# Weight split, root mean square and latent tiles in a two-model kernel: three local reorderings

### Which function is being tuned?

```python
# Fox attention, 16 heads of 64: q, k, v from one projection, a decay added to the logits
logits = einsum('bhqd,bhkd->bhqk', q_b, k) * scale + c_b[..., :, None] - c[..., None, :]
p = softmax(where(mask, logits, -inf)); out = einsum('bhqk,bhkd->bhqd', p, v)

# end of the scan: gate, then a root mean square over each of 2 groups of 256 channels
yg = (y * silu(z)).reshape(b, s, SSD_GROUPS, D_SSD // SSD_GROUPS)
yg = rmsnorm(yg, ones).reshape(b, s, D_SSD) * ssd_norm_w

# latent attention, 8 heads: 64 rows without rotation and 32 rotated rows to each head
q_nope = rmsnorm(q_nope, q_nope_norm_w); q_pe = rope(rmsnorm(q_pe, q_pe_norm_w), cos, sin)
k_nope = rmsnorm(k_nope, k_nope_norm_w); k_pe = rope(rmsnorm(k_pe, k_pe_norm_w), cos, sin)
q_full = concatenate([q_nope, q_pe]); k_full = concatenate([k_nope, broadcast(k_pe)])
```

### What was edited?

In the Fox attention the split of the next weights stands ahead of the staging of heads 0 and 1, on ScalarE and VectorE. In the scan the squares of each token's channels are summed into one column to a block of 128 tokens (squares as stationary side, one column of ones as moving side); root and reciprocal act on 128x4 values, and a diagonal matrix times ones spreads the result over the partitions again; the first two sums stand between heads 6 and 7. The packing of the latent query weights stands at the start of GpSimd's part of the scan, into other memory. In the latent stage VectorE writes a tile of two heads at once, into the even head's tile; ScalarE copies the odd head's 64 rows out of it, and copies the rotated rows of queries as well as keys (32 rows a head), which VectorE adds up for four heads at once.

```diff
@@ -1887,9 +1887,9 @@
     def scalar(self, e):
         m, nc = self.m, self.m.nc
         copy = lambda out, src: nc.scalar.activation(out, src, ACT.Copy)
+        self.ahead(e, 0, "scalar")
         self.stage_high(e, 0)
         self.stage_high(e, 1)
-        self.ahead(e, 0, "scalar")
         for s in range(self.heads):
             p = s // 2 + 1
             for t in range(ST):
@@ -1935,9 +1935,9 @@
             e.wait_ge(m.sem["pv_done"], m.at("pv_done", 2 * p + 2))
             copy(self.out(m, p), m.ps[:, 7, :]).then_inc(m.sem["o_taken"], 1)
+        self.ahead(e, 0, "vector")
         self.stage_low(e, 0)
         self.stage_low(e, 1)
-        self.ahead(e, 0, "vector")
         for s in range(self.heads):
             p = s // 2 + 1
             for t in range(ST):
@@ -2489,9 +2489,9 @@
-    def __init__(self, m, l):
+    def __init__(self, m, l, up):
         super().__init__(m)
-        self.l = l
+        self.l, self.up = l, up
         at = m.tile
         self.adt, self.acs, self.cmask = m.sg[0:MR, 0, 0, :], m.sg[0:MR, 0, 1, :], m.sg[0:MR, 1, 0, :]
         self.dt = m.sg[0:MR, 1, 1, :]
@@ -2578,15 +2578,27 @@
                     last = mm(ps[r:r + 64, bank, cs], self.st[c][:, hs], self.cth[h % 2][:, cs], start=False, stop=True)
             last.then_inc(m.sem["yh_done"], 1)
+        def sums(t):
+            e.wait_ge(m.sem["ysq_ready"], m.at("ysq_ready", t + 1))
+            for c in range(ST):
+                last = mm(ps[:, 2 + t // 2, c:c + 1], m.sq[:, t % 2, c * P:(c + 1) * P], m.ones[:, 0:1], start=t % 2 == 0 and c == 0, stop=True, skip_group_check=True)
+            last.then_inc(m.sem["ysq_used"], 1)
         spread(0)
         for h in range(MH):
             if h + 1 < MH:
                 spread(h + 1)
             out(h)
-        for t in range(4):
-            e.wait_ge(m.sem["ysq_ready"], m.at("ysq_ready", t + 1))
-            last = mm(ps[:, 2 + t // 2, :], m.ones[:], m.sq[:, t % 2, :], start=t % 2 == 0, stop=t % 2 == 1)
-            last.then_inc(m.sem["ysq_used"], 1)
+            if h == 6:
+                sums(0)
+                sums(1)
+        sums(2)
+        sums(3)
+        for g in range(2):
+            e.wait_ge(m.sem["yinv_ready"], m.at("yinv_ready", g + 1))
+            for c in range(ST):
+                last = mm(ps[:, g, c * P:(c + 1) * P], m.ones[:], m.diag[:, c, :], start=True, stop=True)
+            last.then_inc(m.sem["y_spread"], 1)
     def scalar(self, e):
         m, nc = self.m, self.m.nc
@@ -2602,6 +2614,16 @@
         act(self.cd, m.ps[:, 1, 0:32], ACT.Exp).then_inc(m.sem["cd_ready"], 1)
         e.wait_ge(m.sem["dec_arg"], m.at("dec_arg", 1))
         act(self.dec, self.dec, ACT.Exp).then_inc(m.sem["decay_ready"], 1)
+        def squares(t):
+            e.wait_ge(m.sem["y_gated"], m.at("y_gated", t + 1))
+            if due(t - 1):
+                e.wait_ge(m.sem["ysq_used"], m.at("ysq_used", t - 1))
+            act(m.sq[:, t % 2, :], self.y(t), ACT.Square).then_inc(m.sem["ysq_ready"], 1)
+        def std(g):
+            e.wait_ge(m.sem["ysq_used"], m.at("ysq_used", 2 * g + 2))
+            act(m.both[:, 4 * g:4 * g + 4], m.ps[:, 2 + g, 0:ST], ACT.Sqrt, bias=m.eps[:, 0:1], scale=1 / 256).then_inc(m.sem["ystd_ready"], 1)
         for h in range(MH):
             b = 6 if h % 2 else 0
             e.wait_ge(m.sem["bc_ready"], m.at("bc_ready", h + 1))
@@ -2614,18 +2636,18 @@
             for c in range(ST):
                 last = act(self.lh[h % 2][:, c * P:(c + 1) * P], m.ps[:, b + 1, c * P:(c + 1) * P], ACT.Exp, bias=self.nacs[:, 8 * c + h:8 * c + h + 1])
             last.then_inc(m.sem["l_ready"], 1)
-        for t in range(4):
-            e.wait_ge(m.sem["y_gated"], m.at("y_gated", t + 1))
-            if due(t - 1):
-                e.wait_ge(m.sem["ysq_used"], m.at("ysq_used", t - 1))
-            act(m.sq[:, t % 2, :], self.y(t), ACT.Square).then_inc(m.sem["ysq_ready"], 1)
-            if t % 2:
-                e.wait_ge(m.sem["ysq_used"], m.at("ysq_used", t + 1))
-                act(self.eh[t // 2], m.ps[:, 2 + t // 2, :], ACT.Sqrt, bias=m.eps[:, 0:1], scale=1 / 256).then_inc(m.sem["ystd_ready"], 1)
+            if h == 6:
+                squares(0)
+                squares(1)
+        squares(2)
+        std(0)
+        squares(3)
+        std(1)
     def gpsimd(self, e):
         m, nc = self.m, self.m.nc
         tt = nc.gpsimd.tensor_tensor
+        self.up.pack(e)
         for h in range(MH):
             g = h // 4
             e.wait_ge(m.sem["e_ready"], m.at("e_ready", h + 1))
@@ -2691,18 +2713,26 @@
             if h % 2 == 0 and h:
                 gate(h // 2 - 1)
         gate(3)
         for g in range(2):
             e.wait_ge(m.sem["ystd_ready"], m.at("ystd_ready", g + 1))
-            do(nc.vector.reciprocal(self.eh[g], self.eh[g]))
+            r = m.both[:, 4 * g:4 * g + 4]
+            do(nc.vector.reciprocal(r, r))
+            if g:
+                e.wait_ge(m.sem["y_spread"], m.at("y_spread", g))
+            for c in range(ST):
+                last = ts(m.diag[:, c, :], m.c("ident"), r[:, c:c + 1], None, ALU.mult)
+            last.then_inc(m.sem["yinv_ready"], 1)
+            e.wait_ge(m.sem["y_spread"], m.at("y_spread", g + 1))
             for t in (2 * g, 2 * g + 1):
-                last = stt(self.z(t), self.y(t), m.col("ssd_n", 4 * self.l + t), self.eh[g], ALU.mult, ALU.mult)
+                last = stt(self.z(t), self.y(t), m.col("ssd_n", 4 * self.l + t), m.ps[:, g, :], ALU.mult, ALU.mult)
         do(last)
     def end(self):
         finish(self.m, cb_done=2, bt_done=2, xt_done=ST, acs_ready=1, cb_ready=2, rows_turned=1, acsT_ready=1, last_spread=1,
                xdtd_ready=ST - 1, bt_ready2=2, st_ready=ST - 1, st_done=ST - 1, am_ready=MH, decay_ready=1, xdt_ready=ST, l_ready=MH,
                bc_ready=MH, bm_ready=MH, sc_ready=MH, cth_ready=MH, y_gated=4, yh_done=MH, ysq_ready=4, ysq_used=4,
-               a_ready=1, cd_ready=1, dec_arg=1, e_ready=MH, ystd_ready=2)
+               a_ready=1, cd_ready=1, dec_arg=1, e_ready=MH, ystd_ready=2, yinv_ready=2, y_spread=2)
 class LatentUp(Stage):
@@ -2717,7 +2747,7 @@
         self.raw = [m.lat[:, 3, :]] + [m.tile(37 + n) for n in range(1, self.N)]
         self.pe, self.turned = [m.tile(48 + i) for i in range(3)], [m.tile(51 + i) for i in range(3)]
         self.tok_v = m.tile(20, 4)
-        self.packed = m.arena[:, 51 * S:54 * S]
+        self.packed = m.arena[:, 24 * S:27 * S]
     @staticmethod
     def q(m, h):
@@ -2823,17 +2853,36 @@
             else:
                 e.wait_ge(m.chunk_done, self.c0 + 2)
             act(self.tok_v[:, t, :], m.ps[:, 4 + t % 2, :], ACT.Copy).then_inc(m.sem["lv_taken"], 1)
-        e.wait_ge(m.sem["key_turned"], m.at("key_turned", 1))
-        for h in range(MH):
-            last = act(self.k(m, h)[NOPE:QH, :], self.pe[0][0:ROPE, :], ACT.Copy)
-        m.acts(e, last)
-    def gpsimd(self, e):
+        def odd(n):
+            i, key = (n - 3) // 2, (n - 3) % 2
+            e.wait_ge(m.sem["normed"], m.at("normed", n + 1))
+            m.acts(e, act((self.k if key else self.q)(m, 2 * i + 1)[0:NOPE, :], m.tile(8 * key + 2 * i)[NOPE:P], ACT.Copy))
+        def turned(i, key):
+            e.wait_ge(m.sem["key_turned"], m.at("key_turned", 1 if key else 2 + i // 2))
+            for h in (2 * i, 2 * i + 1):
+                rows = 0 if key else ROPE * (h % 4)
+                last = act((self.k if key else self.q)(m, h)[NOPE:QH, :], self.pe[0 if key else 1 + h // 4][rows:rows + ROPE, :], ACT.Copy)
+            return last
+        for i in range(4):
+            odd(2 * i + 3)
+            odd(2 * i + 4)
+            turned(i, True)
+            if i:
+                turned(i - 1, False)
+        m.acts(e, turned(3, False))
+    def pack(self, e):
         m, nc = self.m, self.m.nc
         self.landed(e, 0, self.c0 % 2)
         src = m.w[self.c0 % 2][:, 0:1536].rearrange("p (a n) -> p a n", a=2 * MH)
         nc.gpsimd.tensor_copy(self.packed[:, 1024:1536].rearrange("p (a n) -> p a n", a=2 * MH), src[:, :, NOPE:QH]).then_inc(m.sem["packed"], 1)
         nc.gpsimd.tensor_copy(self.packed[:, 0:1024].rearrange("p (a n) -> p a n", a=2 * MH), src[:, :, 0:NOPE]).then_inc(m.sem["packed"], 1)
+    def gpsimd(self, e):
+        m, nc = self.m, self.m.nc
         for i in range(3):
             e.wait_ge(m.sem["rot_done"], m.at("rot_done", i + 1))
             nc.gpsimd.tensor_tensor(self.pe[i], self.pe[i], m.rope[:, 0, :], ALU.mult).then_inc(m.sem["cos_done"], 1)
@@ -2857,13 +2906,7 @@
         def add(i):
             e.wait_ge(m.sem["rot_taken"], m.at("rot_taken", i + 1))
             e.wait_ge(m.sem["cos_done"], m.at("cos_done", i + 1))
-            if i == 0:
-                tt(self.pe[0], self.pe[0], self.turned[0], ALU.add).then_inc(m.sem["key_turned"], 1)
-                return
-            for r in range(4):
-                rows = slice(ROPE * r, ROPE * r + ROPE)
```

(21 more changed lines are left out.)

### What did one profiled run look like?

One profiled execution on the slowest core, in us unless ns is written; L12 is line 12 of the kernel. 1 busy time (PEld: TensorE's weight loads), 2 busy tenths in 40 slices (PEclk: granted clock), 3 DMA queues, 4 the chain that ended last, 5 costly groups with the idle time before them and its releaser, 6 DMA issues. The chain is left out here.

```text
span 3878.0 us, 44362 instructions
## 1 busy us (share of the span) xinstructions
PE 3611.3 (93%) x16819; PEld 2825.1 (73%) x16819; DVE 2053.9 (53%) x2627; ACT 1078.7 (28%) x1480; POOL 1100.2 (28%) x835
## 2 busy tenths in 40 slices
PE   7999999979999979999899999986899999689999
PEld 6767888757788858887667888762688877267887
DVE  4556556784544475455456545665533356654334
ACT  3542221131312122223452121333322223332121
POOL 0645543700645236340554634012100000130000
PEclk9999999989999989999999999997999999899999
DMA  3215443123444334442214443200133331013332
GB/s 106 61 49 131 128 132 98 52 69 94 136 129 133 90 87 135 126 115 80 66 41 116 131 130 107 80 25 22 55 102 99 87 88 47 22 44 87 92 99 80
DMA packets 554575, 346.08 MB, mean 89 GB/s; under 512 B 33526, under 2 KB 535676, under 8 KB 554428
## 3 DMA queue, kind: packets, MB, share of 16 engines
q1 hardware_dynamic: 540604, 293.80, 27.0%
q0 software_dynamic: 13824, 50.34, 4.5%
HBM read 341.01 MB, written 3.08 MB: 89 GB/s over the span
## 5 line engine op out<-in xcount | busy, mean ns | idle before, releaser
L1241 PE MATMUL ps<-h_hi,w_hi 128*128 128x512 f32 x2880 | 1143.6, 397 | 44.6 <-DVE w_lo L1203 15.3
L1242 PE MATMUL ps<-h_lo,w_hi 128*128 128x512 f32 x2880 | 1126.4, 391 | 0.0
L1243 PE MATMUL ps<-h_hi,w_lo 128*128 128x512 f32 x2880 | 1125.6, 391 | 0.0
L1203 DVE TENSOR_TENSOR w_lo<-w,w_hi 128x2048 fp32r<-128x2048 f32 (+2 forms) x294 | 663.1, 2256 | 138.4 <-ACT w_hi L1196 136.1
L1196 ACT ACTIVATE w_hi<-w 128x2048 fp32r<-128x2048 f32 (+2 forms) x294 | 507.2, 1726 | 713.0 <-PE ps L1243 634.5
L1241 PEld LDWEIGHTS ps<-h_hi,w_hi 128*128 128x128 f32 x2880 | 544.6, 189 | 163.9 <-issue 39.8
L1243 PEld LDWEIGHTS ps<-h_hi,w_lo 128*128 128x128 f32 x2880 | 543.6, 189 | 115.3
L1242 PEld LDWEIGHTS ps<-h_lo,w_hi 128*128 128x128 f32 x2880 | 544.4, 189 | 107.4 <-issue 0.5
L1332 DVE TENSOR_TENSOR sg<-sg,ps 128x512 f32<-128x512 f32 x132 | 90.9, 689 | 718.7 <-ACT sg L1317 718.7
L1241 PE MATMUL ps<-a_hi,w_hi 128*128 128x512 f32 x1056 | 412.4, 391 | 2.6 <-DVE w_lo L1203 2.6
L1243 PE MATMUL ps<-a_hi,w_lo 128*128 128x512 f32 x1056 | 411.0, 389 | 0.0
(11 more groups left out here) (467 smaller groups left out, 3926.0 us busy)
## 6 DMA issues: line engine op xcount, KB each, us to landing
w<-in_ffn_w_gate_up SPq DMA_DIRECT2D x176, 512.0 KB
w<-in_w_ada POOLq DMA_DIRECT2D x96, 512.0 KB, 6.9
w<-in_ffn_w_down SPq DMA_DIRECT2D x64, 704.0 KB
w<-in_w_gate_up SPq DMA_DIRECT2D x88, 512.0 KB
w<-in_w_down SPq DMA_DIRECT2D x32, 704.0 KB
w<-in_fox_w_in SPq DMA_DIRECT2D x32, 512.0 KB
w<-in_w_in SPq DMA_DIRECT2D x14, 1024.0 KB
w<-in_fox_w_in SPq DMA_DIRECT2D x8, 1024.0 KB
```

Source lines behind the costliest of these rows:

```text
L1203: last = nc.vector.tensor_tensor(lo, raw, hi.bitcast(F32), ALU.subtract)
L1241: nc.tensor.matmul(out, hi, a[0][:, k, :], start=k == 0, stop=False)
L1242: nc.tensor.matmul(out, hi, a[1][:, k, :], start=False, stop=False)
L1243: return nc.tensor.matmul(out, lo, a[0][:, k, :], start=False, stop=k == kt - 1)
```

### How long did it take before?

| | us |
|---|---|
| median of 3 runs | 3875.01 |
| the profiled execution | 3879.85 |
| its span | 3878.0 |
| TensorE matmul busy | 3611.3 (93%) |
| VectorE busy | 2053.9 (53%) |
| ScalarE busy | 1078.7 (28%) |
| GpSimd busy | 1100.2 (28%) |
| stretch 2640 to 2680: TensorE busy, granted clock | 24.03 of 40, 0.75 |
| stretch 3360 to 3400: TensorE busy, granted clock | 19.97 of 40, 0.58 |

### What was predicted before the run?

TensorE is busy for 93% of the span, but at the three changed places it idles or runs short matmuls and another engine sets the time. Savings of 10 + 4 + 12.6 = 26.6 us gave 3848 us, range 3838 to 3861.

### Faster or slower?

Run time stayed within half a per cent, down by 0.27%.

The kernel after takes 3865.86 us, the median of 20 runs (3858.26 to 3873.62). The kernel before takes 3875.99 us over 20 runs (3873.09 to 3882.63). The ratio is 0.9973 with a 95% interval of 0.9967 to 0.998: 10.1 us faster, where 27 were forecast. The profiled executions differ by more, 3878.0 against 3865.1 us of span, because that of before lay 3.9 us above its median (3879.85 against 3875.99) and that of after 1.1 us (3866.93 against 3865.86).

The account below looks back on a forecast made before the run.

Parts of the forecast that it names:

- the weight split in Fox: Fox attention: splitting the next weights before the staging removes idle and slow first matmuls, 5 us a layer, 10 in all.
- the end of the scan: Scan end: cheaper reciprocals save 1 us, the packing copy gone 0.6 us, perhaps some slow clock; 2 us a layer, 4 in all.
- the latent tiles: Latent stage: full writes and adds on VectorE, copies on ScalarE; 6.3 us saved a layer, 12.6 in all.
- VectorE falling to about 12.5 us: Latent stage: one full write of 0.75 us a pair and one full add of 0.69 us leave VectorE about 12.5 us.
- ScalarE taking over: Latent stage: ScalarE, starting near 2658.6 with about 13.5 us, becomes the engine that ends it, at about 2672.5.
- The copies: Latent stage: 24 small ScalarE copies, priced from eight at 4.26 us; about 13.5 us with their waits.
- The waits: Latent stage: waits of ScalarE's copies, given 0.7 us within the chain of about 13.5 us.
- The wait that was to vanish: Fox: TensorE's 4.32 us wait for the weight split, counted as 4.3 us of idle a layer to be saved.
- the slow first matmuls: Fox: slow first matmuls behind the wait, counted as about 0.7 us a layer to be saved.
- the reciprocals and sums: Scan end: reciprocals of four columns replace two of 3.35 us, less scaling, spreads, waits and early sums; 1 us saved.
- the packing and the clock: Next stage's start: the packing copy TensorE waits for is gone, 0.6 us, and perhaps some slow clock of its first matmuls.
- a clock that stays up: Start of the stage behind the scan: perhaps some of the slow clock of its first matmuls goes; no separate size given.

### Why was the prediction too high?

The forecast was 26.6 us from three places, each twice: 5 us for the weight split in Fox, 2 for the end of the scan, 6.3 for the latent tiles. 10.1 us were measured. The direction held, the size did not.

**The main cause of the measured gain is the Fox split.** With the first weight split put ahead of the staging, and nothing else, the kernel took 3870.3 us against 3876.8: 6.5 of the 10.1 us, with an interval of 4 to 11. With the scan part alone it took 3877.05 us and with the latent part alone 3876.76, both equal to before within about 3.5 us.

**The main cause of the shortfall is ScalarE in the latent tiles.** The forecast had VectorE falling to about 12.5 us, which held (2645.26 to 2657.91, 12.65 us), and ScalarE taking over with 13.5 us of copies from 2658.6 on, so that the stage ends at 2672.5 and not at 2678.83, 6.3 us saved a layer (2658.6 and 13.5 make 2672.1, a slip of 0.4 us that doesn't bear on the outcome). ScalarE's chain is 18.4 us long (2648.02 to 2666.39). Two terms were mis-sized. The copies had been priced at 0.53 us each (4.26 for eight in before), 12.8 us for 24; they run 14.6 us, since the 64-row ones take 0.63 to 0.65 us and the 32-row ones up to 0.60 (3.58 for six). The waits had been given 0.7 us; inside the chain they are 3.7 (0.72, 2.26, 0.73), above all for the rotated key, which needs a TensorE rotation, a product each of GpSimd and VectorE and VectorE's sum. From the first normalised tile to the attention's first matmul the stage went from 23.57 to 21.60 us: 2.0 us, not 6.3. Even these are not all its own: with the latent part alone the stretch took 22.66 us, 0.9 less than before, and with the scan part alone, the latent code left as it was, 22.86, 0.7 less, as TensorE's clock came back sooner there. That ScalarE's chain held the stage's end is shown by moving eight of its 24 copies to VectorE, which stood idle: the same stretch took 16.74 us and the kernel 3859.67 us against 3865.86. The Trainium skill, ScalarE: Activation LUTs, section What ACT_TABLE_LOAD costs, gives an instruction with immediate scale and bias 186 ns plus 0.833 ns for each element of a lane, less 93 ns back to back; for 512 elements that comes to an estimated 0.52 us. The trace of before agrees (0.53), that of after is above it (0.58 to 0.65).

**Fox: 3.9 and 3.8 us a layer, not 5.** The wait that was to vanish (4.32 us) left 0.94 us: the next projection starts by overwriting the q and k products, and so waits for the low part of both heads' staging. That condition stood in the code and was passed over. Nor did all of the slow first matmuls go; in after the matmuls from 96.8 to 100 still take 0.63 us.

**Scan: 2 us a layer forecast, 0.7 us seen in its stretches, nothing in the median.** The 1 us forecast for the reciprocals and sums came out at 0.7: the sums put between heads 6 and 7 stop a TensorE that has no gap there, for 1.95 us, and the last gate comes 1.2 us later; from that gate to the next stage 10.77 us pass instead of 12.66, 1.9 us won. The other 1 us, for the packing and the clock, came out at nothing. GpSimd's packing, 0.66 us, is off the path, but the clock gives that back: from the next stage's start to its first normalised tile it is 34.21 us before and 34.20 after. Before, TensorE's granted clock over the ten microseconds around the stage's start was 0.66 of its 2.4 GHz level, after, 0.50, its level of 1.2 GHz throughout. The second spread runs at half rate, and the first latent products, which did so before too, do so for longer: the clock is back in the fourth microsecond behind their start before (0.70 over 2625 to 2626, start 2622.25) and in the fifth after (0.62 over 2615 to 2616, start 2611.08). Ahead of the fall TensorE had had one-column sums, a wait of 1.25 us, one spread of 128-column matmuls (1.14 us) and the first microsecond of the next wait; before, it fell only in the fifth microsecond of a wait (0.88 over 2618 to 2619, idle since 2614.07). The forecast had hoped for the opposite, a clock that stays up. The Trainium skill, TensorE: Matmul & The Clock Gate, section HAM oscillation — how this bites in real kernels, describes a kernel whose short groups of matmuls stand between waits and start at the low clock after every one of them. The trace agrees in part: the spread behind the wait of 2.50 us and the latent products behind that of 1.98 run at half rate, the matmuls behind the wait of 1.25 us do not. Filling the idle time here and at the ends of the attentions with matmuls that nobody reads kept the clock at 1.00 over the same stretch, took the second spread from 2.08 to 1.16 us and 2.0 us a layer out of the way from the last gate to the attention (66.57 to 64.61 in the first), and the kernel to 3856.64 us.

**The sum.** The changed stretches of after add up to 13.9 us (3.9 and 3.8 for Fox, 3.1 and 3.1 for scan and latent tiles), where the medians show 10.1. The one profile of after is also 3.0 us ahead at the first staging in Fox, and that is luck: matmuls that the change leaves alone stayed at the full clock (1.00 over 82 to 85), where both profiles of the unchanged kernel (0.61 and 0.50) and that of the kernel with the weight split alone moved (0.51) show them near half. And it loses 3.4 us at the end of the last attention and its projection, in unchanged code, to matmuls at the low clock (the last product with V took 4.07 us there and 2.37 in before). The unchanged kernel shows such a slow start too, once in each of its two profiles and each time at another Fox layer, so it is not the change alone that brings them. At the projections of the second model they stand at none of six places where that model was unchanged and at seven of eight where it was changed, 1.4 us or more each. That speaks for the change making them more frequent there, and two of them would be most of the missing 3.8 us; with one or two profiles of each kernel it is not shown.

### What carries over to other kernels?

When work moves from the engine that ends a stage to an idle one, write out the new chain of that engine with each of its waits and a full price for every small instruction. On ScalarE half the rows hardly made a copy cheaper (0.58 to 0.60 us for 32 rows of 512 columns, 0.63 to 0.65 for 64), so instructions are what to count, and the stage ends with the longer of the two chains. Here eight copies too many on one side were worth 4.9 us a layer. And where long matmuls are replaced by many tiny ones and waits, price what follows at the lower clock first.

### What did the runs show of the hardware?

- The same program with the same 2.54 us wait ahead of the same matmul started its projection once with matmuls of 0.47 and 0.40 us and once with 0.77 and 0.63 us. In the first projection, behind a wait of 2.22 us, the granted clock over 82 to 85 us was 0.50 to 0.62 in seven profiles and 1.00 in that of after. The two profiles of the unchanged kernel differ by 4.1 us of span (3878.0 and 3873.9).
- The 20 runs of after spread over 15.4 us (3858.26 to 3873.62), those of before over 9.5 us (3873.09 to 3882.63). In after the four fastest had a mean granted clock of 0.973, the four slowest 0.968 to 0.970.
- The kernel after with 88 more matmuls (32 in each mixer of the second model, 12 in each Fox layer), put where TensorE had been idle, was 9.2 us faster than the one without.
- A matmul with a single moving column and a full 128x128 stationary side cost 0.12 us (1.95 us for 16), about half of the 0.23 us from one 512-column matmul to the next in the projections.
